# Moving the next block's projections ahead of the current block's tail in the first layer of a hybrid decoder

## The chip, the cores and the metric

The program runs on all 8 cores of one Trainium2 chip. Each core computes one prompt sequence of 2048 positions and 128 sample positions, and nothing passes between the cores. The metric is the device time of the slowest core, in microseconds (us).

## What is computed

The model has two layers; the change touches the mixer of layer 0, which has two halves. This is the reference, cut to that mixer:

```python
def sgu_mix(u, v, ln_g, ln_b, w_s, b_s):            # half A: gMLP gating in chunks of 128 positions
    vn = layer_norm(v, ln_g, ln_b)
    ...
    mixed = jnp.einsum('gts,bnsgd->bntgd', w, vc) + b_s[...]
    return u * mixed.reshape(b, l, SGU_WIDTH), ...

def retention(q, k, v, s0):                          # half B: per head, chunks of 128 positions
    ...
    def step(s, inp):
        qc, kc, vc = inp
        sc = jnp.einsum('bihd,bjhd->bhij', qc, kc) * decay
        o = (jnp.einsum('bhij,bjhe->bihe', sc, vc)
             + jnp.einsum('bihd,bhde->bihe', qc, s) * xi[None, :, :, None])
        s = s * chunk_decay[:, None, None] + jnp.einsum('bjhd,bjhe->bhde', kc * zeta[None, :, :, None], vc)
        return s, o

def even_mixer(h, ...):
    u, v, q, k, vr, gate = jnp.split(h @ w_in, EVEN_SPLITS, axis=-1)
    a_out, v_rows = sgu_mix(jax.nn.gelu(u), jax.nn.gelu(v), ln_g, ln_b, w_s, b_s)
    q, k = rotary(q, ...), rotary(k, ...) * (RET_DK ** -0.5)
    o, s = retention(q, k, vr, s0)
    o = o * lax.rsqrt(jnp.mean(o * o, axis=-1, keepdims=True) + EPS)
    b_out = o * jax.nn.silu(gate)
    return jnp.concatenate([a_out, b_out], axis=-1) @ w_out, ...
```

The rest (window attention, cross attention, MLP, the norms between) is computed by both kernels with the same instructions.

## The kernel before, in words

Activations lie with the model dimension on the 128 partitions. The 2176 positions of a core are worked in five blocks (`BLKS`): four prompt blocks of 512 positions and one sample block of 128. H holds the normed activations of all blocks, X the residual. There is no scheduler: every engine executes its instructions in the order in which the Python code emits them, and helpers (L201 for a group of matmuls, L206 for ScalarE, L209, L213 and L217 for VectorE or GpSimd) add semaphore waits for the tiles they read and write. So the order of the Python text is the order in each queue. The eight PSUM banks ps0 to ps7 are handed out in turn by `kb.ps()`; `hold=True` keeps a bank out of the turn until `kb.pfree`, which acts on the turn only. A matmul into a bank that was handed out again still waits until the last reader of the bank is done.

**Half A** (gMLP), for each block: the u projection (8 groups of 8 matmuls) with a Gelu of each group into GU; then four chunks of 128 positions in a pipeline of depth 2 (v projection, Gelu, layer norm on VectorE and GpSimd, the spatial matmuls, and AO = GU times their result on VectorE); then the output projection of AO by Wo (8 groups of 8), each group added to X.

**Half B** (retention), for each of four heads and each block: the q and k projections (4 groups of 8 matmuls of 512 columns, each pair rotated by VectorE into t1 and t2 with the table `tab`, which SP loads, and added by GpSimd into QK); the v projection (4 groups of 8 matmuls of 256 columns, copied to Vt by ScalarE); for the four chunks a score matmul (masked by VectorE into scT4) and a transposing matmul (copied to kTM4 by ScalarE); the gate projection (2 groups of 8, Silu on ScalarE into SG); the state updates; the output projection of the block before (`pending`); and the outputs of the four chunks, each in a held bank of its own. Then comes what is called the norm tail below: squares of the outputs on ScalarE (osq), eight norm matmuls into one bank (pn), Ln and Exp on ScalarE (r24, behind a load of their activation table), SGr = SG times r24 on GpSimd, and four products BO on VectorE, which read the outputs' banks. The last prompt block projects its own BO at once, the sample block runs other code. Tiles tab, QK, Vt and SG exist once, so a block's values are overwritten by the next block's.

Of the kernel before, what the change touches and what calls it, by code (L numbers as in the profile page):

```python
# [8 lines left out]
BF16 = mybir.dt.bfloat16  # L9
AF = mybir.ActivationFunctionType  # L10
# [7 lines left out]
BLKS = [(0, 512), (512, 512), (1024, 512), (1536, 512), (2048, 128)]  # L18
# [210 lines left out]
def build_program():  # L229
# [148 lines left out]
    def layer0_mixer():  # L378
        norm_all(0)
        wprefetch()  # L380
        with ExitStack() as sc:
# [18 lines left out]
            Wv, Wvt = wuse(1)  # L400
            Wo, Wot = wuse(2)
            Wu3, Wv3, Wo3 = w3(Wu, 0, 8, 1024), w3(Wv, 0, 8, 1024), w3(Wo, 0, 8, 1024)
            for bi, (c0, n) in enumerate(BLKS):
                smp = bi == 4
                for oc in range(8):
                    pt, ptk = kb.ps()
                    kb.mm(pt[:, 0:n], [(Wu3[:, kc, oc * 128:(oc + 1) * 128], H[:, kc, c0:c0 + n]) for kc in range(8)],
                          [Wut, Ht[bi]], [ptk])
                    kb.act(GU[:, oc, 0:n], pt[:, 0:n], AF.Gelu_apprx_tanh, [ptk], [GUt])
                def sgu_chunk(bi, c0, ch, smp):  # L410
                    t0 = c0 + ch * 128
                    db = ch % 2
                    zvb, zvtb, vnbb, vnbtb = zv2[db], zvt2[db], vnb2[db], vnbt2[db]
                    st6b, sttb, mvb, mvtb = st62[db], stt2[db], mv2[db], mvt2[db]
                    pv = []
                    for hf in range(2):
                        pt, ptk = kb.ps(hold=True)
                        pv.append((pt, ptk))
                        kb.mm(pt[:, :], [(H[:, kc, t0:t0 + 128], Wv3[:, kc, hf * 512:(hf + 1) * 512]) for kc in range(8)],
                              [Wvt, Ht[bi]], [ptk])  # L420
                    yield
                    for hf in range(2):
                        pt, ptk = pv[hf]
                        kb.act(zvb[:, hf * 512:(hf + 1) * 512], pt[:, :], AF.Gelu_apprx_tanh, [ptk], [zvtb])
                        kb.pfree(pt)
                    for hf in range(2):
                        kb.op("dve", [zvtb], [sttb],
                              lambda h, hf=hf: h.bn_stats(out=st6b[:, hf, :], in_=zvb[:, hf * 512:(hf + 1) * 512]))
                    kb.op("dve", [sttb], [mvtb],
                          lambda h: h.bn_aggr(out=mvb[:, 0:2], in_=st6b[:].rearrange("p a b -> p (a b)")))  # L430
                    kb.act(mvb[:, 2:3], mvb[:, 1:2], AF.Sqrt, [mvtb], [mvtb], bias=EPS, scale=1.0)
                    kb.recip(mvb[:, 2:3], mvb[:, 2:3], [mvtb], [mvtb])
                    kb.stt(mvb[:, 3:4], mvb[:, 0:1], -1.0, mvb[:, 2:3], ALU.mult, ALU.mult, [mvtb], [mvtb])
                    kb.ts(zvb[:], zvb[:], mvb[:, 2:3], mvb[:, 3:4], ALU.mult, ALU.add, [zvtb, mvtb], [zvtb])
                    kb.tt(zvb[:], zvb[:], lng[:], ALU.mult, [zvtb, lt], [zvtb], en="pool")
                    if smp:
                        kb.tt(zvb[:], zvb[:], lnb[:], ALU.add, [zvtb, lt], [zvtb], en="pool")
                        kb.dma("sp", o_sguv, zvb[:], [zvtb], [])
                        kb.copy(vnbb[:], zvb[:], [zvtb], [vnbtb])
                    else:  # L440
                        kb.tt(vnbb[:], zvb[:], lnb[:], ALU.add, [zvtb, lt], [vnbtb], en="pool")
                    yield
                    pA, pAt = kb.ps(hold=True)
                    pB, pBt = kb.ps(hold=True)
                    for oc in range(8):
                        g = oc // 2
                        pp, ppt = (pA, pAt) if oc < 4 else (pB, pBt)
                        wsel = wst[:, (4 + g) if smp else g, :]
                        brow = (bsS if smp else bsP)[0:1, g * 128:(g + 1) * 128]
                        kb.mm(pp[:, (oc % 4) * 128:(oc % 4 + 1) * 128],  # L450
                              [(vnbb[:, oc * 128:(oc + 1) * 128], wsel), (onerow, brow)],
                              [vnbtb, wstt, Ct], [ppt])
                    yield
                    kb.tt(AO[:, 0:4, ch * 128:(ch + 1) * 128], GU[:, 0:4, ch * 128:(ch + 1) * 128],
                          pA[:, :].rearrange("p (a b) -> p a b", a=4), ALU.mult, [GUt, pAt], [AOt])
                    kb.tt(AO[:, 4:8, ch * 128:(ch + 1) * 128], GU[:, 4:8, ch * 128:(ch + 1) * 128],
                          pB[:, :].rearrange("p (a b) -> p a b", a=4), ALU.mult, [GUt, pBt], [AOt])
                    kb.pfree(pA)
                    kb.pfree(pB)

                kb.pipeline([sgu_chunk(bi, c0, ch, smp) for ch in range(n // 128)], 2)
                for oc in range(8):
                    pt, ptk = kb.ps()
                    kb.mm(pt[:, 0:n], [(Wo3[:, kc, oc * 128:(oc + 1) * 128], AO[:, kc, 0:n]) for kc in range(8)],
                          [Wot, AOt], [ptk])
                    xadd(oc, c0, n, pt, ptk, bi)
# [12 lines left out]
        with ExitStack() as sc:  # L479
# [12 lines left out]
            scT4 = kb.sb(sc, "scT4", [128, 4, 128], BF16)  # L492
            kTM4 = kb.sb(sc, "kTM4", [128, 4, 128], BF16)
            Sb5 = kb.sb(sc, "Sb5", [128, 5, 256], BF16)
            osq2 = kb.sb(sc, "osq2", [128, 2, 2, 128], BF16)
            BO2 = kb.sb(sc, "BO2", [128, 2, 2, 512], BF16)
            scT4t, kTM4t = [Tok() for _ in range(4)], [Tok() for _ in range(4)]
            Sb5t = [Tok() for _ in range(5)]
# [1 line left out]
            r24 = kb.sb(sc, "r24", [128, 512], F32)  # L500
            SGr = kb.sb(sc, "SGr", [128, 2, 512], BF16)
            r24t, SGrt = Tok(), Tok()
            scT, kTM, osq, r2, BO = scT4[:, 0, :], kTM4[:, 0, :], osq2[:, 0], r24[:, 0:128], BO2[:, 0]
            scTt, kTMt, osqt, r2t, BOt = scT4t[0], kTM4t[0], osq2t[0], r24t, BO2t[0]
            Sbf, Sbft = Sb5[:, 0, :], Sb5t[0]

            def outproj(hd, bi, c0, n, BOb, BObt):
# [6 lines left out]
            for hd in range(4):  # L514
# [5 lines left out]
                kb.op("dve", [], [S32t], lambda h: h.memset(S32[:], 0.0))  # L520
                kb.op("dve", [], [Sb5t[0]], lambda h: h.memset(Sb5[:, 0, :], 0.0))
                pending = None
                for bi, (c0, n) in enumerate(BLKS):
                    smp = bi == 4
                    kb.dma("sp", tab[:, :, 0:n], d_rt0[hd, :, :, c0:c0 + n], [], [tabt])
                    for qk in range(2):
                        pa, pat = kb.ps()
                        pb, pbt = kb.ps()
                        kb.mm(pa[:, 0:n], [(Wh3[:, kc, qk * 256:qk * 256 + 128], H[:, kc, c0:c0 + n]) for kc in range(8)],
                              [Wht, Ht[bi]], [pat])  # L530
                        kb.mm(pb[:, 0:n], [(Wh3[:, kc, qk * 256 + 128:qk * 256 + 256], H[:, kc, c0:c0 + n]) for kc in range(8)],
                              [Wht, Ht[bi]], [pbt])
                        kb.tt(t1[:, 0:n], pa[:, 0:n], tab[:, 2 * qk, 0:n], ALU.mult, [pat, tabt], [t1t])
                        kb.tt(t2[:, 0:n], pb[:, 0:n], tab[:, 2 * qk + 1, 0:n], ALU.mult, [pbt, tabt], [t2t])
                        kb.tt(QK[:, qk, 0:n], t1[:, 0:n], t2[:, 0:n], ALU.add, [t1t, t2t], [QKt], en="pool")
                    for ch in range(n // 128):
                        t0 = c0 + ch * 128
                        pt, ptk = kb.ps()
                        kb.mm(pt[:, 0:256], [(H[:, kc, t0:t0 + 128], Wh3[:, kc, 512:768]) for kc in range(8)],
                              [Wht, Ht[bi]], [ptk])  # L540
                        kb.copy(Vt[:, ch, :], pt[:, 0:256], [ptk], [Vtt], en="act")

                    def gate_proj():
                        for ec in range(2):
# [5 lines left out]
                    if not smp:  # L550
# [29 lines left out]
                        for ch in range(nch):  # L580
# [4 lines left out]
                            for ec in range(2):  # L585
                                kb.mm(po[:, ec * 128:(ec + 1) * 128],
                                      [(Vt[:, ch, ec * 128:(ec + 1) * 128], scT4[:, ch, :]),
                                       (Sb5[:, g % 5, ec * 128:(ec + 1) * 128], QK[:, 0, cs])],
                                      [Vtt, scT4t[ch], Sb5t[g % 5], QKt], [pot])
                        pn, pnt = kb.ps(hold=True)  # L590
                        for pr in range(2):
                            for ch in (2 * pr, 2 * pr + 1):
                                po, pot = POs[ch]
                                ob = ch % 2
                                kb.act(osq2[:, ob].rearrange("p a b -> p (a b)"), po[:, 0:256], AF.Square, [pot], [osq2t[ob]])
                            for ch in (2 * pr, 2 * pr + 1):
                                ob = ch % 2
                                kb.mm(pn[:, ch * 128:(ch + 1) * 128], [(o256, osq2[:, ob, ec, :]) for ec in range(2)], [osq2t[ob], Ct], [pnt])
                        kb.act(r24[:], pn[:, :], AF.Ln, [pnt], [r24t], bias=cf[:, EPSC:EPSC + 1], scale=1.0)
                        kb.pfree(pn)  # L600
                        kb.act(r24[:], r24[:], AF.Exp, [r24t], [r24t], scale=-0.5)
# [652 lines left out]
```

How the kernel before makes its waits and increments, by code:

```python
    def sync(self, e, deps):  # L124
        for d in deps:
            if d is None:
                continue
            s, v = d
            if s.owner is e:
                if e.name == "pe":
                    continue
                if s.base + v < e.n - 1:
                    continue
            if e.seen.get(s, 0) >= v:
                continue
            e.h.wait_ge(s.h, v)
            e.seen[s] = v
# [19 lines left out]
    def op(self, en, reads, writes, fn):  # L157
        e = self.eng[en]
        self.sync(e, self._deps(reads, writes))
        ins = fn(e.h)
        d = self.tick(e)
        ins.then_inc(d[0].h, 1)
        self._update(d, reads, writes)
# [1 line left out]
    def dma(self, q, out, in_, reads, writes):  # L165
        e = self.eng[q]
        ring = self.rings[q]
        s = ring[self.ri[q] % len(ring)]
        self.ri[q] += 1
        deps = self._deps(reads, writes)
        if s.count:
            deps.append((s, s.count))
        self.sync(e, deps)
        e.h.dma_start(out=out, in_=in_).then_inc(s.h, 16)
        s.count += 16
        self._update((s, s.count), reads, writes)
```

## Time and profile before

| | us |
|---|---|
| median of 2 runs (3973.34 to 3975.45) | 3974.4 |
| the profiled execution | 3971.67 |
| its span on the slowest core (core 1) | 3970.1 |
| spans of the other cores | 3935.4 to 3968.7 |
| PE busy (67% of the span) | 2641.1 |
| VectorE busy (36%) | 1447.8 |
| ScalarE busy (24%) | 943.9 |
| GpSimd busy (9%) | 339.6 |

In the profile PE is TensorE, DVE is VectorE, ACT is ScalarE, POOL is GpSimd and SP the engine that issues most transfers. Busy shares are means over the whole span. Half A runs from about 100 to 512 us, half B from 512 to about 1262 us. PE's clock has two levels, 1.2 and 2.4 GHz; the profile prints the granted clock as a share, 0.50 for the first and 1.00 for the second.

### The profile page before, as it was taken

How to read it: one execution, taken by the hardware profiler on the slowest of the kernel's cores; microseconds unless marked ns; L12 is line 12 of the kernel's file. 1: busy time of each engine (PE TensorE's matmuls, PEld its weight loads, DVE VectorE, ACT ScalarE, POOL GpSimd, SP SyncE). 2: the span in 40 equal slices, each digit the busy share in tenths (PEclk: the TensorE clock that was granted, in tenths of full speed). 3: DMA queues.
4: the chain of work that ended last, by engine and by line, in shares of the span. 5: the costliest groups of instructions: out<-in, count | busy, mean ns of one | idle time of the engine just before them, and what ended most of it. 6: DMA issues, size and time to landing. Idle time of an engine off the chain costs nothing.

```text
span 3970.1 us, 49932 instructions; the slowest of 8 cores (3935.4 to 3970.1 us)
## 1 busy us (share of the span) xinstructions
PE 2641.1 (67%) x16873; PEld 1449.2 (37%) x16873; DVE 1447.8 (36%) x2710; ACT 943.9 (24%) x1720; POOL 339.6 (9%) x352
## 2 busy tenths in 40 slices
PE   0467756657472378588888576666663775888883
PEld 0123333323241233244444255555552332444441
DVE  0322224233333212455555432332232224555554
ACT  1222213223232232311111212222332332111112
POOL 0121211111110011000000001111110110000000
PEclk9677877777696699799999788888876997999996
DMA  6400041231304364211112130000024552121102
GB/s 174 77 0 1 0 101 39 84 77 55 89 33 100 77 93 68 50 22 25 41 22 43 22 74 6 4 4 6 4 55 95 87 75 43 22 43 22 22 1 90
DMA packets 115524, 193.00 MB, mean 49 GB/s; under 512 B 3532, under 2 KB 84428, under 8 KB 110668
## 3 DMA queue, kind: packets, MB, share of 16 engines
q0 software_dynamic: 60080, 116.08, 17.0%
q1 hardware_dynamic: 55196, 73.72, 6.0%
q8 instruction: 142, 2.33, 0.2%
q14 instruction: 106, 0.87, 0.1%
HBM read 278.86 MB, written 27.00 MB: 77 GB/s over the span
## 4 chain that ended last, share of the span: by engine, by line
PE 55%; ACT 12%; DVE 10%; DMA 10%; issue 7%; POOL 5%; DVEq 1%; ACTq 0%; POOLq 0%; SPq 0%
PE ps L201 54%; ACT sb_sq L206 2%; POOL sb_QTc L209 2%; ACT sb_r L206 2%; DVE sb_hid L209 1%; DMA rets<-sb_st 1%; DVE sb_H L217 1%; DVE sb_AT L209 1%; ACT sb_rr L206 1%; ACT L206 1%; DMA sb_WR<-wslots 1%; DMA sb_wst<-wst 1%; DMA memk<-sb_kvo 1%; DVE sb_X L209 1%; ACT sb_E L206 1%
## 5 line engine op out<-in xcount | busy, mean ns | idle before, releaser
L201 PE MATMUL ps<-sb_H,sb_WR 128*128 128x512 bf16 (+2 forms) x5920 | 1054.0, 338 | 168.8 <-SPq L191 105.6
L201 PEld LDWEIGHTS ps<-sb_H,sb_WR 128*128 128x128 bf16 x5920 | 549.7, 101 | 627.6 <-issue 223.3
L209 DVE TENSOR_TENSOR sb_X<-sb_X,ps 128x512 f32<-128x512 f32 (+1 forms) x920 | 559.3, 608 | 399.9 <-PE ps L201 368.8
L201 PE MATMUL ps<-sb_hid,sb_WR 128*128 128x512 bf16 (+1 forms) x2560 | 483.4, 347 | 134.4 <-DVE sb_hid L209 134.4
L206 ACT ACTIVATE sb_r<-ps 128x512 f32<-128x512 f32 (+1 forms) x324 | 171.9, 531 | 926.2 <-PE ps L201 918.7
L201 PEld LDWEIGHTS ps<-sb_hid,sb_WR 128*128 128x128 bf16 x2560 | 224.6, 98 | 393.3 <-issue 166.5
L209 DVE TENSOR_TENSOR sb_hid<-sb_r 128x512 bf16<-128x512 f32 (+1 forms) x320 | 196.0, 612 | 324.6 <-ACT sb_r L206 320.0
L201 PE MATMUL ps<-sb_sq,sb_cbf 128*128 128x512 bf16 (+1 forms) x280 | 105.8, 557 | 268.5 <-ACT sb_sq L206 268.5
L217 DVE SCALAR_TENSOR_TENSOR sb_H<-sb_X,sb_cf,sb_rs 128x512 bf16<-128x512 f32 (+1 forms) x240 | 161.1, 671 | 214.5 <-ACT sb_rs L206 192.6
L201 PE MATMUL ps<-sb_AT,sb_WR 128*128 128x512 bf16 (+2 forms) x1088 | 192.0, 345 | 46.1 <-DVE sb_AT L209 46.1
L209 DVE TENSOR_TENSOR sb_AT<-ps,sb_rr 64x128 bf16<-64x128 f32 x272 | 78.5, 288 | 275.9 <-ACT sb_rr L206 210.9
L968 PE MATMUL ps<-sb_cbf 128*128 128x256 bf16 x272 | 92.6, 352 | 126.6 <-POOL sb_QTc L209 125.2
L206 ACT ACT_TABLE_LOAD x76 | 97.5, 1283 | 296.4 <-PE ps L201 239.3
L201 PEld LDWEIGHTS ps<-sb_AT,sb_WR 128*128 128x128 bf16 x1088 | 112.5, 107 | 124.9 <-issue 53.4
L201 PEld LDWEIGHTS ps<-sb_sq,sb_cbf 128*128 128x128 bf16 x280 | 34.0, 137 | 339.5 <-issue 339.2
L206 ACT ACTIVATE sb_Ee<-ps 128x512 bf16<-128x512 f32 x136 | 76.5, 594 | 332.2 <-PE ps L976 330.9
L201 PE MATMUL ps<-sb_WR,sb_H 128*128 128x256 bf16 (+1 forms) x952 | 149.7, 315 | 0.7 <-DVE sb_t L217 0.7
L174 POOL DMA_DIRECT2D sb_WR<-wslots x36 | 19.5, 542 | 1527.4 <-PE ps L201 1262.4
L209 DVE TENSOR_TENSOR sb_AT<-ps,sb_rden 128x512 bf16<-128x512 f32 x64 | 44.3, 692 | 271.5 <-ACT sb_Eb L206 132.4
L209 POOL TENSOR_TENSOR sb_QTc<-sb_t 64x256 bf16<-64x256 f32 (+1 forms) x144 | 99.2, 689 | 478.6 <-DVE sb_t L217 331.1
L206 ACT ACTIVATE sb_sq<-sb_X 128x4096 bf16<-128x4096 f32 (+1 forms) x35 | 108.3, 3093 | 111.2 <-DMA sb_X<-xT 64.4
L217 DVE SCALAR_TENSOR_TENSOR sb_t<-ps,sb_cf,sb_tb 128x256 f32<-128x256 f32 (+1 forms) x180 | 77.1, 465 | 134.2 <-POOL sb_QTc L209 81.2
(135 smaller groups left out, 2515.6 us busy)
## 6 DMA issues: line engine op xcount, KB each, us to landing
sb_WR<-wslots POOLq DMA_DIRECT2D x36, 2048.0 KB, 14.9
sb_tab<-rt SPq DMA_DIRECT2D x16, 1024.0 KB, 5.5
sb_KbT<-cmkT POOLq DMA_DIRECT2D x32, 512.0 KB, 6.3
sb_Vb<-cmv POOLq DMA_DIRECT2D x32, 512.0 KB, 7.7
sb_X<-xT SPq DMA_DIRECT2D x4, 2048.0 KB, 21.8
sb_st<-state SPq DMA_DIRECT2D x8, 1024.0 KB, 5.9
rets<-sb_st SPq DMA_DIRECT2D x8, 1024.0 KB, 9.8
yT<-sb_yo SPq DMA_DIRECT2D x4, 2048.0 KB, 6.9
```

The lines of the kernel that those rows point to most:

```text
L174: e.h.dma_start(out=out, in_=in_).then_inc(s.h, 16)
L201: ins = h.matmul(out, l, r, start=(i == 0), stop=(i == n - 1))
L206: self.op("act", reads, writes, lambda h: h.activation(out=out, in_=in_, func=func, **kw))
L209: self.op(en, reads, writes, lambda h: h.tensor_tensor(out=out, in0=a, in1=b, op=op))
L217: lambda h: h.scalar_tensor_tensor(out=out, in0=a, scalar=s, in1=b, op0=op0, op1=op1))
L968: h.matmul(pS[:, e2 * 256:(e2 + 1) * 256], ident, mask, start=True, stop=False, skip_group_check=True)
```

## The change

In half A the u projection becomes a function. That of the next block is emitted after the chunk pipeline and ahead of the output projection of the current block. In half B the q/k projection and the v projection become two functions. For prompt blocks 0 to 2 (`bi < 3`) those of the next block are emitted inside the norm tail of the current one: q/k behind the four squares and ahead of the norm matmuls, v behind the norm matmuls and ahead of Ln. The squares get four buffers (osq4) where there were two. The first block of each head and the sample block call both functions where they stood before.

```diff
-            for bi, (c0, n) in enumerate(BLKS):
-                smp = bi == 4
+            def uproj(bi):
+                c0, n = BLKS[bi]
                 for oc in range(8):
...
+            uproj(0)
+            for bi, (c0, n) in enumerate(BLKS):
+                smp = bi == 4
...
                 kb.pipeline([sgu_chunk(bi, c0, ch, smp) for ch in range(n // 128)], 2)
+                if bi + 1 < len(BLKS):
+                    uproj(bi + 1)
                 for oc in range(8):
...
-            osq2 = kb.sb(sc, "osq2", [128, 2, 2, 128], BF16)
+            osq4 = kb.sb(sc, "osq4", [128, 4, 2, 128], BF16)
+            osq4t = [Tok() for _ in range(4)]
...
-                for bi, (c0, n) in enumerate(BLKS):
-                    smp = bi == 4
+
+                def p0_qk(bi, hd=hd, Wh3=Wh3, Wht=Wht):
+                    c0, n = BLKS[bi]
                     kb.dma("sp", tab[:, :, 0:n], d_rt0[hd, :, :, c0:c0 + n], [], [tabt])
...
+                def p0_v(bi, Wh3=Wh3, Wht=Wht):
+                    c0, n = BLKS[bi]
                     for ch in range(n // 128):
...
+                p0_qk(0)
+                p0_v(0)
+                for bi, (c0, n) in enumerate(BLKS):
+                    smp = bi == 4
+                    if smp:
+                        p0_qk(bi)
+                        p0_v(bi)
...
+                        for ch in range(nch):
+                            po, pot = POs[ch]
+                            kb.act(osq4[:, ch].rearrange("p a b -> p (a b)"), po[:, 0:256], AF.Square, [pot], [osq4t[ch]])
+                        if bi < 3:
+                            p0_qk(bi + 1)
                         pn, pnt = kb.ps(hold=True)
-                        for pr in range(2):
-                            for ch in (2 * pr, 2 * pr + 1):
-                                po, pot = POs[ch]
-                                ob = ch % 2
-                                kb.act(osq2[:, ob].rearrange("p a b -> p (a b)"), po[:, 0:256], AF.Square, [pot], [osq2t[ob]])
-                            for ch in (2 * pr, 2 * pr + 1):
-                                ob = ch % 2
-                                kb.mm(pn[:, ch * 128:(ch + 1) * 128], [(o256, osq2[:, ob, ec, :]) for ec in range(2)], [osq2t[ob], Ct], [pnt])
+                        for ch in range(nch):
+                            kb.mm(pn[:, ch * 128:(ch + 1) * 128], [(o256, osq4[:, ch, ec, :]) for ec in range(2)], [osq4t[ch], Ct], [pnt])
+                        if bi < 3:
+                            p0_v(bi + 1)
                         kb.act(r24[:], pn[:, :], AF.Ln, [pnt], [r24t], bias=cf[:, EPSC:EPSC + 1], scale=1.0)
```

**ScalarE, from the gate of one prompt block to the copies of the next** (SG is Silu of the gate, Sb the state in bf16, osq the squares, r Ln and then Exp of the norm, Vt the v copies, kTM the transposed keys). Before:

```order
L206 ACTIVATE sb_SG<-ps 128x512 x2
L206 ACTIVATE sb_Sb<-sb_S 128x256 x4
L206 ACTIVATE sb_osq<-ps 128x256 x4
L206 ACTIVATE sb_r<-ps,sb_cf 128x512
L206 ACTIVATE sb_r<-sb_r 128x512
L206 ACTIVATE sb_Vt<-ps 128x256 x4
L206 ACTIVATE sb_kTM<-ps 128x128 x4
```

In the changed kernel:

```order
L206 ACTIVATE sb_Sb<-sb_S 128x256 x4
L206 ACTIVATE sb_osq<-ps 128x256 x4
L206 ACTIVATE sb_Vt<-ps 128x256 x4
L206 ACTIVATE sb_r<-ps,sb_cf 128x512
L206 ACTIVATE sb_r<-sb_r 128x512
L206 ACTIVATE sb_kTM<-ps 128x128 x4
L206 ACTIVATE sb_SG<-ps 128x512 x2
```

The four Vt copies of the next block stand ahead of Ln and Exp, where they stood behind them.

**TensorE, from block 0 to block 1 of head 0** (sb_H or sb_WR against 512 columns is q/k, against 256 columns v; osq is the norm, QK the scores, cbf with QK the transposes). The outputs of block 0 lie in ps5, ps6, ps7 and ps0 in both kernels. Before:

```order
L201 MATMUL ps1<-sb39_osq2,sb6_cbf 128x128 x8
L201 MATMUL ps2<-sb2_H,sb4_WR1 128x512 x8
L201 MATMUL ps3<-sb2_H,sb4_WR1 128x512 x8
L201 MATMUL ps4<-sb2_H,sb4_WR1 128x512 x8
L201 MATMUL ps5<-sb2_H,sb4_WR1 128x512 x8
L201 MATMUL ps6<-sb4_WR1,sb2_H 128x256 x8
L201 MATMUL ps7<-sb4_WR1,sb2_H 128x256 x8
L201 MATMUL ps0<-sb4_WR1,sb2_H 128x256 x8
L201 MATMUL ps1<-sb4_WR1,sb2_H 128x256 x8
L201 MATMUL ps2<-sb27_QK 128x128
L201 MATMUL ps3<-sb6_cbf,sb27_QK 128x128
L201 MATMUL ps4<-sb27_QK 128x128
```

In the changed kernel:

```order
L201 MATMUL ps1<-sb2_H,sb4_WR1 128x512 x8
L201 MATMUL ps2<-sb2_H,sb4_WR1 128x512 x8
L201 MATMUL ps3<-sb2_H,sb4_WR1 128x512 x8
L201 MATMUL ps4<-sb2_H,sb4_WR1 128x512 x8
L201 MATMUL ps1<-sb39_osq4,sb6_cbf 128x128 x8
L201 MATMUL ps2<-sb4_WR1,sb2_H 128x256 x8
L201 MATMUL ps3<-sb4_WR1,sb2_H 128x256 x8
L201 MATMUL ps4<-sb4_WR1,sb2_H 128x256 x8
L201 MATMUL ps2<-sb4_WR1,sb2_H 128x256 x8
L201 MATMUL ps3<-sb27_QK 128x128
L201 MATMUL ps4<-sb6_cbf,sb27_QK 128x128
L201 MATMUL ps5<-sb27_QK 128x128
```

The q/k groups passed the norm matmuls. The score and transpose matmuls that stood in ps2, ps3, ps4, ps5, and so on, now begin in ps3 and ps4, and the third to sixth of the eight fall on ps5, ps6, ps7 and ps0.

**VectorE at the same place** (BO2 is the product that reads an output's bank, t1 and t2 the rotation, scT4 the masked scores). Before:

```order
L209 TENSOR_TENSOR sb40_BO2<-ps5,sb42_SGr 128x2x128
L209 TENSOR_TENSOR sb40_BO2<-ps6,sb42_SGr 128x2x128
L209 TENSOR_TENSOR sb40_BO2<-ps7,sb42_SGr 128x2x128
L209 TENSOR_TENSOR sb40_BO2<-ps0,sb42_SGr 128x2x128
L209 TENSOR_TENSOR sb28_t1<-ps2,sb26_tab 128x512
L209 TENSOR_TENSOR sb29_t2<-ps3,sb26_tab 128x512
L209 TENSOR_TENSOR sb28_t1<-ps4,sb26_tab 128x512
L209 TENSOR_TENSOR sb29_t2<-ps5,sb26_tab 128x512
L209 TENSOR_TENSOR sb36_scT4<-ps2,sb6_cbf 128x128
L209 TENSOR_TENSOR sb36_scT4<-ps4,sb6_cbf 128x128
L209 TENSOR_TENSOR sb36_scT4<-ps6,sb6_cbf 128x128
L209 TENSOR_TENSOR sb36_scT4<-ps0,sb6_cbf 128x128
```

In the changed kernel:

```order
L209 TENSOR_TENSOR sb28_t1<-ps1,sb26_tab 128x512
L209 TENSOR_TENSOR sb29_t2<-ps2,sb26_tab 128x512
L209 TENSOR_TENSOR sb28_t1<-ps3,sb26_tab 128x512
L209 TENSOR_TENSOR sb29_t2<-ps4,sb26_tab 128x512
L209 TENSOR_TENSOR sb40_BO2<-ps5,sb42_SGr 128x2x128
L209 TENSOR_TENSOR sb40_BO2<-ps6,sb42_SGr 128x2x128
L209 TENSOR_TENSOR sb40_BO2<-ps7,sb42_SGr 128x2x128
L209 TENSOR_TENSOR sb40_BO2<-ps0,sb42_SGr 128x2x128
L209 TENSOR_TENSOR sb36_scT4<-ps3,sb6_cbf 128x128
L209 TENSOR_TENSOR sb36_scT4<-ps5,sb6_cbf 128x128
L209 TENSOR_TENSOR sb36_scT4<-ps7,sb6_cbf 128x128
L209 TENSOR_TENSOR sb36_scT4<-ps1,sb6_cbf 128x128
```

The rotation of the next block passed the four BO products; the masked scores did not.

## Rows read from the trace of the kernel before

**Rows 1.** Cores: us from first to last instruction, granted TensorE clock.

```profile
core 1: 3970.1 us, clock 0.838
```

**Rows 2.** Page, part 4: the chain that ended last, shares by engine.

```profile
PE 55%; ACT 12%; DVE 10%; DMA 10%; issue 7%; POOL 5%; DVEq 1%; ACTq 0%; POOLq 0%; SPq 0%
```

**Rows 3.** TensorE's waits, 545.5 to 1270 us: who waited <- for whom: total us, times, longest.

```profile
PE ps L201 <- ACT sb_osq L206: 107.9, 36, 23.0
PE ps L201 <- DVE sb_BO L209: 47.3, 8, 7.3
```

**Rows 4.** The same for 100 to 545 us (gMLP).

```profile
PE ps L201 <- DVE sb_AO L209: 5.6, 5, 1.1
```

**Rows 5.** TensorE in order of time: start, us, instructions [idle before <- releaser]; one transition.

```profile
597.07 0.31 PE L201 MATMUL ps<-sb_QK,sb_Sb 128*128 128x128 bf16 x1
598.11 0.59 PE L201 MATMUL ps<-sb_osq,sb_cbf 128*128 128x128 bf16 x4 [0.72 <-ACT sb_osq L206]
599.10 0.65 PE L201 MATMUL ps<-sb_osq,sb_cbf 128*128 128x128 bf16 x4 [0.41 <-ACT sb_osq L206]
599.55 8.97 PE L201 MATMUL ps<-sb_H,sb_WR 128*128 128x512 bf16 x32
608.36 3.66 PE L201 MATMUL ps<-sb_WR,sb_H 128*128 128x256 bf16 x32
612.77 0.22 PE L201 MATMUL ps<-sb_QK 128*128 128x128 bf16 x1 [0.76 <-POOL sb_QK L209]
613.85 0.38 PE L201 MATMUL ps<-sb_H,sb_WR 128*128 128x512 bf16 x1
```

**Rows 6.** ScalarE in the same transition.

```profile
598.57 0.66 ACT L206 ACTIVATE sb_osq<-ps 128x256 bf16<-128x256 f32 x2 [0.44 <-PE ps L201]
599.83 1.28 ACT L206 ACT_TABLE_LOAD   x1 [0.60 <-PE ps L201]
601.91 0.63 ACT L206 ACTIVATE sb_r<-sb_r 128x512 f32<-128x512 f32 x1
612.16 0.39 ACT L206 ACTIVATE sb_Vt<-ps 128x256 bf16<-128x256 f32 x1 [0.49 <-PE ps L201]
```

**Rows 7.** GpSimd in the same transition.

```profile
602.68 2.13 POOL L209 TENSOR_TENSOR sb_SGr<-sb_SG,sb_r 128x1024 bf16<-128x1024 bf16 x1 [21.25 <-ACT sb_r L206]
```

**Rows 8.** VectorE in the same transition.

```profile
604.92 2.01 DVE L209 TENSOR_TENSOR sb_BO<-ps,sb_SGr 128x256 bf16<-128x256 f32 x4 [7.84 <-POOL sb_SGr L209]
606.85 1.28 DVE L209 TENSOR_TENSOR sb_t<-ps,sb_tab 128x512 f32<-128x512 f32 x2
613.09 1.05 DVE L209 TENSOR_TENSOR sb_scT<-ps,sb_cbf 128x128 bf16<-128x128 f32 x4 [2.05 <-PE ps L201]
```

**Rows 9.** TensorE: one covered output projection, then the four behind an uncovered norm tail.

```profile
617.73 3.62 PE L201 MATMUL ps<-sb_BO,sb_WR 128*128 128x512 bf16 x16
669.19 6.50 PE L201 MATMUL ps<-sb_BO,sb_WR 128*128 128x512 bf16 x16 [7.32 <-DVE sb_BO L209]
850.35 6.37 PE L201 MATMUL ps<-sb_BO,sb_WR 128*128 128x512 bf16 x16 [7.32 <-DVE sb_BO L209]
1030.50 5.06 PE L201 MATMUL ps<-sb_BO,sb_WR 128*128 128x512 bf16 x16 [7.32 <-DVE sb_BO L209]
1210.17 5.68 PE L201 MATMUL ps<-sb_BO,sb_WR 128*128 128x512 bf16 x16 [7.32 <-DVE sb_BO L209]
```

**Rows 10.** Stretches: us, busy of PE, PEld, DVE, ACT, POOL, granted clock, DMA share, GB/s.

```profile
565.80:572.70 6.90, 5.73 (x23) 2.20 (x22) 0.28 (x1) 4.23 (x8) 1.11 (x1) 0.51 0.00 0
669.20:675.00 5.80, 5.80 (x14) 2.01 (x15) 3.79 (x6) 0.00 (x0) 0.00 (x0) 0.50 0.35 122
```

**Rows 11.** ScalarE in the gMLP: two table switches.

```profile
257.81 0.20 ACT L206 ACTIVATE sb_mv<-sb_mv 128x1 f32<-128x1 f32 x1
258.03 1.28 ACT L206 ACT_TABLE_LOAD   x1
259.32 1.29 ACT L206 ACTIVATE sb_zv<-ps 128x512 f32<-128x512 f32 x2
```

More of the change, by code:

```diff
@@ L494, in layer0_mixer @@
             Sb5 = kb.sb(sc, "Sb5", [128, 5, 256], BF16)
-            osq2 = kb.sb(sc, "osq2", [128, 2, 2, 128], BF16)
+            osq4 = kb.sb(sc, "osq4", [128, 4, 2, 128], BF16)
+            osq4t = [Tok() for _ in range(4)]
+            osq2 = osq4
             BO2 = kb.sb(sc, "BO2", [128, 2, 2, 512], BF16)
@@ L502, in layer0_mixer @@
             r24t, SGrt = Tok(), Tok()
-            scT, kTM, osq, r2, BO = scT4[:, 0, :], kTM4[:, 0, :], osq2[:, 0], r24[:, 0:128], BO2[:, 0]
-            scTt, kTMt, osqt, r2t, BOt = scT4t[0], kTM4t[0], osq2t[0], r24t, BO2t[0]
+            scT, kTM, osq, r2, BO = scT4[:, 0, :], kTM4[:, 0, :], osq4[:, 0], r24[:, 0:128], BO2[:, 0]
+            scTt, kTMt, osqt, r2t, BOt = scT4t[0], kTM4t[0], osq4t[0], r24t, BO2t[0]
             Sbf, Sbft = Sb5[:, 0, :], Sb5t[0]
```

## The prediction

> **What bounds the kernel now.** I read the cores first: core 1 is the slowest, 3970.1 us at a mean granted clock of 0.838 [rows 1]. Its profiled execution took 3971.7 us, so 1.6 us lie around the span, and the median of the runs shown, 3974.4, is 2.7 us above it. The chain that ended last is TensorE (PE) for 55% [rows 2], so I went on with PE's waits in the two stages that the change touches. In the gMLP, PE waits for AO five times, 5.6 us in all [rows 4]. In the retention stage the waits that bear on the change are those for the squares (osq), 107.9 us in 36, most of it in the sample blocks, and for BO, 47.3 us in 8 [rows 3].
>
> Then I read one transition from a prompt block to the next on each engine; there are twelve (4 heads, 3 transitions). The last output matmul starts at 597.07, four norm matmuls each follow a wait of 0.72 and 0.41 us for squares, and the next block's q/k projection starts at 599.55 [rows 5]. The norm tail begins on ScalarE at 599.83 with a table load, and goes through Ln, Exp (601.91), SGr on GpSimd (602.68) to the four BO products on VectorE, which end at 604.92 + 2.01 = 606.93: 7.10 us [rows 6 to 8]. The reader is to see that these 7.10 us cost PE nothing: the q/k projection runs from 599.55 to 608.36, the v projection to 612.02, and the next score matmul waits 0.76 us only [rows 5].
>
> **The change part by part.**
>
> *Squares.* From 597.07 to the q/k start at 599.55 are 2.48 us, 0.1 of it the output matmul itself (half-clock matmuls of 128 columns). The 2.4 us go, since q/k now needs nothing from the squares. The eight norm matmuls come back behind q/k: four take 0.45 us here (599.10 to 599.55), at half clock, so eight cost about 0.45 us at the full clock that the end of q/k has reached. Gain 1.95 us per transition; no less than 1.1 (the two waits) and no more than 2.4. The squares themselves then lie under q/k. The rotation on VectorE and GpSimd's QK adds lie under q/k and v. SP loads the next table once the rotation has read `tab`, now earlier, and a whole block ahead of its use; I cost that at nothing, and the move past GpSimd's SGr likewise, since both QK adds end before Ln is due.
>
> *Norm tail.* Here the cover goes. ScalarE has the four Vt copies ahead of Ln, and the last ends 0.53 us behind the v projection (612.16 + 0.39 against 612.02) [rows 5, 6]. That ScalarE and VectorE do not pass a waiting instruction is what the trace suggests: VectorE took t1 at 606.85, behind BO, although it was idle before BO and the first q group was complete by then [rows 8]. So the tail of 7.10 us starts 0.53 us behind the v projection. What is late next: of the eight score and transpose matmuls the first two find free banks; the third to sixth go to the banks of the block's own outputs, which BO has still to read, and the masks scT4 stand behind BO on VectorE. The gate projection needs the first score's bank, so the first scT4: 1.05 / 4 = 0.26 us [rows 8], and some 0.2 us of passing signals (612.55 Vt end to 612.77 is the nearest gap). From the end of v to the gate: 0.53 + 7.10 + 0.26 + 0.2 = 8.1 us, where it is 613.85 - 612.02 = 1.83 now [rows 5]. Loss 6.3 us per transition, with PE idle for about 6.
>
> *Clock.* What follows such a wait can be read: the last prompt block of each head already has its tail uncovered. PE waits 7.32 us for BO and then needs 6.50, 6.37, 5.06 and 5.68 us for 16 matmuls of 512 columns that take 3.62 when covered [rows 9]; in the first of the four the granted clock is 0.50 (1.2 GHz) over the 5.8 us from 669.2 to 675.0 [rows 10]. The gate projection is also 16 matmuls of 512 columns, behind nearly the same wait. Loss 2.9, 2.75, 1.4 or 2.1 us, mean 2.3, which I take as the nearest rows; ends 1.4 and 2.9, and zero if the clock holds. The q/k projection runs at half clock at its start already (0.51 from 565.8 to 572.7 [rows 10]) because of the sparse outputs ahead of it, and I leave that as it is; without the pauses for squares it might begin lower or longer, at most 0.5 us.
>
> Sum per transition: -1.95 + 6.3 + 2.3 = +6.65, times twelve +79.8 us.
>
> *Table load, by row and by page.* The chain holds one table load, now directly behind a Vt copy instead of behind a wait. The row for a load directly behind an activation: Sqrt ends at 258.01, the load starts at 258.03 and the next Gelu at 259.32, so the load costs 1.28 us and nothing else [rows 11]; I use that. The Trainium skill, page "ScalarE: Activation LUTs", section "What ACT_TABLE_LOAD costs", gives about 1283 ns for the load, as here, plus about 1380 ns for a drain at every switch. By the page the tail would be an estimated 1.38 us longer, twelve times 16.6 us; the rows show no such drain.
>
> *Last block of each head.* Its second pair of squares waited 0.44 us for the first norm matmuls [rows 6]; with four buffers it need not, and its tail is on the path: 4 x 0.42 = 1.7 us gained.
>
> *gMLP.* Of five waits of 1.12 us for AO four now lie under the u projection [rows 4]: 4.5 us at most, 2.2 if the clock rises at the same instant and the time gained is time at half clock. I take 3.3. The Gelus of GU then stand ahead of the output projection, and are done by the next v projection; VectorE's additions to X move under the v projection, where VectorE has nothing until the Gelus of v. I cost these at nothing.
>
> Total: 79.8 - 1.7 - 3.3 = +74.8 us. On the profiled execution 4046.5, on the median **4049 us**.
>
> **The rivals.** A difference of 2%, about what a measurement of this kernel can tell from no change, is 79.5 us: from 3894.9 to 4053.9 counts as the same, so the forecast lies just inside.
>
> - *The tail stays covered* (not slower). If Ln, Exp and SGr got done under the v projection, only the gains would be left: 12 x 1.95 + 1.7 + 3.3 = 28 us, 3946 us. It decides whether the tail starts at least 5.8 us sooner than the last Vt copy lets it. For it: ScalarE is only 24% busy. Against it: the copies' place in the queue, and the order on VectorE [rows 8]. Chance 0.05. The Trainium skill, page "PSUM — Partial Sum Buffer", section "Engine vs sequencer instructions", calls the ScalarE and VectorE queues strict FIFO, which speaks against this rival as the row does.
> - *The half clock is dearer.* The gate always costs the 2.9 of the first head and q/k 0.5 more: 12 x (-1.95 + 6.3 + 3.4) - 5 = +88, 4062 us. For it: two of four rows are near 2.9; against it the other two. Chance 0.25.
> - *The half clock is cheaper.* The clock holds through the wait, or returns at once: 12 x (-1.95 + 6.3) - 5 = +47, 4021 us; with the 1.4 of the third head 4038. For it: the new wait is about 1 us shorter, and broken by two matmuls. Chance 0.15.
> - *A drain ahead of the table load* appears where none did: 1.38 us more per transition is 16.6 us, 4065 us. Chance 0.04.
>
> The remaining 0.51 is the forecast, 4038 to 4060 by the ends of its terms.
>
> **How the numbers follow.** The predicted time is the forecast's. The range runs from 4021 (clock cheap) to 4068 (clock dear, with 6 us for the terms I cost at nothing); outside it are the covered tail and a little of each side. Slower by over 2% (above 4053.9): the dear clock, the drain and a tenth of the forecast, 0.34. Faster by over 2% would need 79 us of gain where 28 are to be had: 0.01. Within 2%: 0.65.
>
> **What would show it.** Right: in each of the twelve transitions PE idle some 6 us for BO behind the second score-stage matmul, PE's wait for BO up from 47 us in 8 to about 120 us in 20 or more; Ln starting 1.3 us behind the last Vt copy; the gate projection at 5 to 6.5 us with a granted clock of 0.50, where covered ones take 3.6; q/k starting with no wait behind the last output. Wrong: Ln ahead of a Vt copy, or score matmuls that do not wait for BO; then the sum loses its 6.3. If the waits come but the gate keeps 3.6 us, the clock term failed alone.

## The result and the profile after

The changed kernel is slower. Its median is 4043.5 us (nine runs, 4030.4 to 4350.3), beside 3975.4 for the kernel before on the same chip; the ratio is 1.0159, 95% interval 1.0143 to 1.0176. Three of the nine runs, 4122.8 us and more, in which the cores of one die or of both had a lower granted clock, stay out of the ratio, as such runs do out of all comparisons below. On the 3974.4 us of the kernel before, the ratio is 63 us more, or 4037.6; 4049 was forecast, and the range was 4021 to 4068. By the bound of 2% it is no difference that counts, though the interval leaves no doubt of the sign.

The profiled execution took 4030.4 us, 58.7 more than before; the mean span of the eight cores rose by 64.2 us (3952.3 to 4016.5). First the slowest core, the chain that ended last, and TensorE's (PE's) waits from 540 to 1340 us (who waited for whom: total us, times, longest), to be read beside [rows 1 to 3]:

```profile
core 0: 4028.8 us, clock 0.835
```

```profile
PE 57%; ACT 12%; DVE 10%; DMA 10%; issue 6%; POOL 4%; DVEq 1%; ACTq 0%; POOLq 0%; SPq 0%
```

```profile
PE ps L201 <- DVE sb_BO L209: 131.7, 56, 7.7
PE ps L201 <- ACT sb_osq L206: 95.4, 8, 23.9
```

The reader sees that the mean clock hardly moved, that PE's waits for squares fell from 36 to 8, and that its waits for BO rose from 47.3 us in 8 to 131.7 in 56. In the gMLP (100 to 525 us) one wait for AO is left of five [rows 4]:

```profile
PE ps L201 <- DVE sb_AO L209: 1.0, 1, 1.0
```

One transition, in order of time (start, us, [idle before <- releaser]). PE, beside [rows 5]:

```profile
562.74 7.07 PE L201 MATMUL ps<-sb_H,sb_WR 128*128 128x512 bf16 x32
569.65 0.61 PE L201 MATMUL ps<-sb_osq,sb_cbf 128*128 128x128 bf16 x8
570.09 3.66 PE L201 MATMUL ps<-sb_WR,sb_H 128*128 128x256 bf16 x32
573.59 0.22 PE L201 MATMUL ps<-sb_QK 128*128 128x128 bf16 x1
573.64 0.22 PE L201 MATMUL ps<-sb_cbf,sb_QK 128*128 128x128 bf16 x1
579.95 0.27 PE L201 MATMUL ps<-sb_QK 128*128 128x128 bf16 x1 [6.09 <-DVE sb_BO L209]
...
581.97 6.38 PE L201 MATMUL ps<-sb_H,sb_WR 128*128 128x512 bf16 x16
588.19 0.60 PE L201 MATMUL ps<-sb_Vt,sb_kTM 128*128 128x256 bf16 x4
```

ScalarE, GpSimd and VectorE in it, beside [rows 6 to 8]:

```profile
573.90 0.38 ACT L206 ACTIVATE sb_Vt<-ps 128x256 bf16<-128x256 f32 x1 [0.49 <-PE ps L201]
574.30 1.28 ACT L206 ACT_TABLE_LOAD   x1
575.60 0.69 ACT L206 ACTIVATE sb_r<-ps,sb_cf 128x512 f32<-128x512 f32 x1
576.38 0.63 ACT L206 ACTIVATE sb_r<-sb_r 128x512 f32<-128x512 f32 x1
```

```profile
577.15 2.13 POOL L209 TENSOR_TENSOR sb_SGr<-sb_SG,sb_r 128x1024 bf16<-128x1024 bf16 x1 [5.00 <-ACT sb_r L206]
```

```profile
579.38 2.01 DVE L209 TENSOR_TENSOR sb_BO<-ps,sb_SGr 128x256 bf16<-128x256 f32 x4 [8.71 <-POOL sb_SGr L209]
581.31 0.68 DVE L209 TENSOR_TENSOR sb_scT<-ps,sb_cbf 128x128 bf16<-128x128 f32 x3
```

The q/k projection no longer waits for squares. The norm tail starts behind the last Vt copy (574.28), the third score-stage matmul waits 6.09 us for the first BO product, and the gate projection starts at 581.97, 8.22 us behind the end of v (573.75). The granted clock (the third number from the end, before the DMA share and GB/s) in two of these gates:

```profile
581.97:588.35 6.38, 6.38 (x20) 2.38 (x19) 0.31 (x2) 2.37 (x4) 0.00 (x0) 0.56 0.01 3
619.24:624.07 4.83, 4.83 (x20) 2.00 (x19) 0.45 (x2) 2.08 (x4) 0.00 (x0) 0.75 0.00 0
```

In the kernel before, the gate at 613.85 ran at 1.00 and took 3.45 us to the state product:

```profile
613.85:617.30 3.45, 3.45 (x18) 1.56 (x18) 0.29 (x2) 1.81 (x4) 0.00 (x0) 1.00 0.58 221
```

The table gives, for this kernel and for those of the next section, the mean of the twelve transitions on the slowest core, in us, read from PE's rows as above. The norm matmuls stand in the first column where they come ahead of q/k, in the second where they come behind q or q/k.

| kernel | last output to q/k | q/k start to v | v | end of v to gate | gate to state product | sum |
|---|---|---|---|---|---|---|
| before | 2.50 | 8.68 | 3.66 | 2.03 | 3.45 | 20.32 |
| changed | 0.10 | 9.04 | 3.66 | 8.16 | 5.14 | 26.10 |
| v late | 0.10 | 8.90 | 3.66 | 4.13 | 5.04 | 21.83 |
| busy | 0.09 | 8.51 | 3.66 | 8.10 | 3.45 | 23.81 |
| split | 0.10 | 8.77 | 3.66 | 0.83 | 3.45 | 16.81 |
| packed | 0.09 | 9.01 | 3.66 | 2.68 | 5.98 | 21.42 |
| four buffers | 1.97 | 8.64 | 3.66 | 2.11 | 3.45 | 19.83 |
| norm first | 2.01 | 8.29 | 3.66 | 8.24 | 5.01 | 27.21 |

The change costs 5.78 us a transition, 69 us in twelve. The gMLP and the last blocks give back some 5 and 1.4, so 63 us stand against 64.2 in the mean span. What lies outside the table, from the state product to the next last output, is the same in the kernels before and changed (10.85 and 10.80 us).

### The profile page after: what moved, and what is told of

It reads as the page before. It is cut to its first block, busy times and chain, and to the rows that moved or that the text cites. A ratio compares the mean times of both kernels' runs of the same rounds, so it can differ in the third digit from the quotient of the medians.

```text
span 4028.8 us, 49826 instructions; the slowest of 8 cores (4000.0 to 4028.8 us)
## 1 busy us (share of the span) xinstructions
PE 2654.2 (66%) x16873; PEld 1451.6 (36%) x16873; DVE 1449.1 (36%) x2710; ACT 939.5 (23%) x1720; POOL 339.6 (8%) x352
## 4 chain that ended last, share of the span: by engine, by line
PE 57%; ACT 12%; DVE 10%; DMA 10%; issue 6%; POOL 4%; DVEq 1%; ACTq 0%; POOLq 0%; SPq 0%
PE ps L201 55%; ACT sb_sq L206 2%; POOL sb_QTc L209 2%; ACT sb_r L206 2%; DVE sb_hid L209 1%; DMA rets<-sb_st 1%; DVE sb_AT L209 1%; DVE sb_H L217 1%; ACT L206 1%; ACT sb_rr L206 1%; DMA sb_WR<-wslots 1%; DMA sb_wst<-wst 1%; DVE sb_X L209 1%; DMA memk<-sb_kvo 1%; ACT sb_E L206 1%
## 5 line engine op out<-in xcount | busy, mean ns | idle before, releaser
L201 PE MATMUL ps<-sb_H,sb_WR 128*128 128x512 bf16 (+2 forms) x5920 | 1079.8, 344 | 164.2 <-SPq L191 101.2
L201 PEld LDWEIGHTS ps<-sb_H,sb_WR 128*128 128x128 bf16 x5920 | 558.6, 103 | 638.9 <-issue 249.2
```

Source lines behind the costliest of these rows:

```text
L201: ins = h.matmul(out, l, r, start=(i == 0), stop=(i == n - 1))
```

## The experiments

The theory: Ln queues behind the Vt copies on ScalarE, so the norm tail has no cover; the score banks and scT wait for BO; and behind the wait PE's clock is lower for the gate. Against it stood that moving q/k, or the norm matmuls, costs the time, and that the gate is slow for a reason other than its clock.

**v behind Ln and Exp.**

```diff
-                        if bi < 3:
-                            p0_v(bi + 1)
                         kb.act(r24[:], pn[:, :], AF.Ln, [pnt], [r24t], ...)
...
                         kb.act(r24[:], r24[:], AF.Exp, [r24t], [r24t], scale=-0.5)
+                        if bi < 3:
+                            p0_v(bi + 1)
```

> The changed kernel, except that the v projection is written behind Ln and Exp, so ScalarE takes Ln and Exp ahead of the four Vt copies; q/k stays ahead of the norm matmuls. Theory (the tail is late because Ln queues behind the Vt copies, and the gate is slow because of the wait this makes): from the end of v to the gate 3.4 to 4 us instead of 8.16, the gate to the first state product 3.5 to 4 instead of 5.14, together some 5.8 us less in each of 12 transitions, so about 70 us below the changed kernel, 3965 to 3985. Rival (moving q/k itself, or the banks that the score matmuls now fall on, cost the time, whatever order Ln and Vt have): 4020 to 4045.

Measured: ratio to before 1.0013 (0.9999 to 1.0028), so some 58 us less than the changed kernel (51 by the table). ScalarE and PE in one transition:

```profile
606.69 1.28 ACT L206 ACT_TABLE_LOAD   x1 [7.36 <-PE ps L201]
607.99 0.69 ACT L206 ACTIVATE sb_r<-ps,sb_cf 128x512 f32<-128x512 f32 x1
608.77 0.63 ACT L206 ACTIVATE sb_r<-sb_r 128x512 f32<-128x512 f32 x1
609.30 1.79 ACT L206 ACTIVATE sb_Vt<-ps 128x256 bf16<-128x256 f32 x4
```

```profile
612.34 0.22 PE L201 MATMUL ps<-sb_cbf,sb_QK 128*128 128x128 bf16 x1 [1.36 <-DVE sb_BO L209]
...
614.18 4.93 PE L201 MATMUL ps<-sb_H,sb_WR 128*128 128x512 bf16 x16
```

With ScalarE's order changed and q/k left where the change puts it, 4.03 of the 6.13 us by which v to gate had grown are gone, so they were the price of the Vt copies ahead of Ln. The other 2.1 stay (4.13 where 3.4 to 4 was expected): the norm matmuls stand behind q/k, the table load waits for them until 606.69, and only v's 3.66 us are left to cover the tail. The gate missed its figure: it kept 5.04 us, and the granted clock is low behind this shorter, broken wait too (PE busy is the first number behind the comma: 1.49 of 4.29 us ahead of it):

```profile
609.81:614.10 4.29, 1.49 (x9) 0.72 (x8) 2.02 (x7) 1.82 (x6) 1.86 (x1) 0.93 0.43 168
614.18:619.10 4.92, 4.92 (x20) 2.01 (x19) 0.41 (x3) 1.85 (x3) 0.00 (x0) 0.73 0.00 0
```

**Norm matmuls ahead of q/k again, v left ahead of Ln.**

```diff
-                        if bi < 3:
-                            p0_qk(bi + 1)
                         pn, pnt = kb.ps(hold=True)
...
                         if bi < 3:
+                            p0_qk(bi + 1)
                             p0_v(bi + 1)
```

> The changed kernel with the norm matmuls back ahead of q/k; v stays written ahead of Ln. Theory (only v's place ahead of Ln uncovers the tail): v end to gate stays at 8.2, gate at about 5.1, BO waits as in the changed kernel, and the gap comes back to about 1.95: 12 x (1.85 - 0.36) = 18 us above the changed kernel, about 4061. Rival (the late norm matmuls hold the tail up): v end to gate back under 3, time near before, 3960 to 3980.

Measured: 4048.5 and 4042.0 us, too few for an interval, and the changed kernel's lie between 4030.4 and 4046.7, so by time alone it is not shown to be slower than the changed kernel; the rival's 3960 to 3980 is out. The mean span of the cores is 4031.1 and 4029.5 us, where the changed kernel's lies between 4014.9 and 4019.5, some 13 us more; the twelve transitions of the table give the same 13 (27.21 - 26.10 = 1.11 each). PE and ScalarE:

```profile
564.36 1.20 PE L201 MATMUL ps<-sb_osq,sb_cbf 128*128 128x128 bf16 x8 [0.92 <-ACT sb_osq L206]
...
583.33 0.26 PE L201 MATMUL ps<-sb_cbf,sb_QK 128*128 128x128 bf16 x1 [6.15 <-DVE sb_BO L209]
```

```profile
577.27 0.38 ACT L206 ACTIVATE sb_Vt<-ps 128x256 bf16<-128x256 f32 x1 [0.49 <-PE ps L201]
...
578.97 0.69 ACT L206 ACTIVATE sb_r<-ps,sb_cf 128x512 f32<-128x512 f32 x1
```

The norm matmuls begin at 564.36, over ten microseconds ahead of the first Vt copy (574.60), and Ln still starts behind the last one, at 578.97. With v ahead of Ln the tail is uncovered in full, with the norm matmuls behind q/k (8.16 us from v to gate) or ahead of it (8.24).

**PE kept busy through the wait.**

```diff
+                    return pt, ptk
...
-                            p0_v(bi + 1)
+                            pf, pft = p0_v(bi + 1)
+                            kb.mm(pf[:, :], [(Wh3[:, kc % 8, 0:128], H[:, kc % 8, c0:c0 + n])
+                                             for kc in range(26)], [Wht, Ht[bi]], [pft])
```

> The changed kernel with 26 more matmuls of 512 columns behind the v projection, whose result nothing uses, so that PE works through the wait (26 x 0.216 = 5.6 us of the 6.1). Theory (the gate is slow because its clock is halved after the idle wait): the gate to the first state product back from 5.14 to about 3.5, v end to gate unchanged at 8.2 (filler included), so some 20 us less than the changed kernel, about 4023. Rival (the gate is slow for another reason, say a wait for its banks or operands): gate stays at 5.1, time at 4043 or above.

Measured: ratio 1.0088 (1.0053 to 1.0122), some 28 us less than the changed kernel, with more work in it. PE and the clock:

```profile
584.28 0.22 PE L201 MATMUL ps<-sb_QK 128*128 128x128 bf16 x1 [0.31 <-DVE sb_BO L209]
...
585.06 3.61 PE L201 MATMUL ps<-sb_H,sb_WR 128*128 128x512 bf16 x16
```

```profile
577.90:583.30 5.40, 5.39 (x25) 2.44 (x25) 0.54 (x2) 2.27 (x3) 2.14 (x1) 1.00 0.17 66
585.06:588.60 3.54, 3.54 (x19) 1.65 (x18) 0.49 (x3) 1.96 (x4) 0.00 (x0) 1.00 0.00 0
```

The wait is as long as in the changed kernel (8.10 to the gate), its operands and banks are the same, and the gate takes 3.45 us again at a granted clock of 1.00. The gate's 1.69 us are the clock's. A further 0.5 us came from a faster q/k (8.51 against 9.04), which was not foreseen.

**Other banks for the scores and the gate.**

```diff
+                        pt, ptk = kb.ps()
+                        pk, pkt = kb.ps()
                         for ch in range(nch):
...
-                            kb.mm(pt[:, 0:128], [(QK[:, 1, cs], QK[:, 0, cs])], [QKt], [ptk])
+                            kb.mm(pt[:, cs], [(QK[:, 1, cs], QK[:, 0, cs])], [QKt], [ptk])
...
+                        if bi > 0:
+                            kb.pi += 4
                         gate_proj()
```

> The changed kernel, with the four score products in one bank and the four transposes in another (eight banks before), and the gate's two banks chosen past the four that hold the block's outputs. Theory (the gate is late because its bank, and those of the scores, are read by instructions behind the four BO products): PE's six waits for BO go, the gate needs only Ln to be done, so it starts some 2.6 us behind the end of v instead of 8.16 and runs in the wait; the state product then waits for the masked scores behind BO, some 9.3 us behind v instead of 13.3, and the output projection behind it may run at half clock (up to 1.5 us more). 2.5 to 4 us less per transition, 30 to 48 us below the changed kernel, 3995 to 4013. Rival (PE needs something else of the tail, not the banks): the gate still starts 8 us behind v, no change.

Measured: ratio 1.0024 (1.0011 to 1.0037), some 54 us less than the changed kernel, a little more than expected. PE:

```profile
609.44 3.61 PE L201 MATMUL ps<-sb_H,sb_WR 128*128 128x512 bf16 x16 [2.23 <-ACT sb_r L206]
615.34 1.03 PE L201 MATMUL ps<-sb_Vt,sb_kTM 128*128 128x256 bf16 x4 [2.29 <-DVE sb_scT L209]
616.17 4.93 PE L201 MATMUL ps<-sb_BO,sb_WR 128*128 128x512 bf16 x16
```

The tail is as late as in the changed kernel, but the gate stands in the wait. What stopped it were the banks, as the prediction had it: freed of them it waits for Ln alone. The state product then waits for scT, which stands behind BO, and the output projection takes 4.93 us instead of 3.62. Little of that reaches the next block: from the state product to the next last output it is 11.28 us, where the changed kernel has 10.80.

**The four buffers alone.** On the kernel before, `osq4` and its two loops, with the norm matmuls and all projections in their old places:

```diff
-                        for pr in range(2):
-                            for ch in (2 * pr, 2 * pr + 1):
...
+                        for ch in range(nch):
+                            po, pot = POs[ch]
+                            kb.act(osq4[:, ch]..., po[:, 0:256], AF.Square, [pot], [osq4t[ch]])
+                        for ch in range(nch):
+                            kb.mm(pn[:, ch * 128:(ch + 1) * 128], [(o256, osq4[:, ch, ec, :]) ...
```

> The kernel before with the four buffers for the squares alone: all four squares, then all four norm matmuls, then q/k as before. Theory (most of the gap is ScalarE's time for the squares, which only work moved ahead can fill): the gap from the last output to q/k 2.5 to about 1.95 (four squares take 1.19 us in a row), 0.55 a transition, and 0.42 in the last block of each head: 12 x 0.55 + 4 x 0.42 = 8 us below before. Rival (the four buffers are what closes the gap, the moved projection is not needed): gap under 0.5, 25 us or more below before.

Measured: ratio 0.9961 (0.9947 to 0.9975), 10 to 21 us. PE:

```profile
602.64 1.09 PE L201 MATMUL ps<-sb_osq,sb_cbf 128*128 128x128 bf16 x8 [0.72 <-ACT sb_osq L206]
603.53 2.67 PE L201 MATMUL ps<-sb_H,sb_WR 128*128 128x512 bf16 x6
```

The gap went from 2.50 to 1.97, as expected; the rest of it needs work moved ahead. The transitions and the last blocks (0.56 us in the one read) make 12 x 0.49 + 4 x 0.56 = 8 us. The mean span of the cores says about the same, 9 us (3947.0 beside 3956.1 for the kernel before on the same chip); why the slowest core, by which the ratio goes, gains more is not shown.

**The gMLP part alone.**

```diff
-            for bi, (c0, n) in enumerate(BLKS):
-                smp = bi == 4
+            def uproj(bi):
+                c0, n = BLKS[bi]
...
+            uproj(0)
+            for bi, (c0, n) in enumerate(BLKS):
+                smp = bi == 4
...
                 kb.pipeline([sgu_chunk(bi, c0, ch, smp) for ch in range(n // 128)], 2)
+                if bi + 1 < len(BLKS):
+                    uproj(bi + 1)
```

> The kernel before with the gMLP part of the change alone (the u projection of the next block ahead of the output projection); retention as before. Theory (four of five waits for AO are covered, nothing is lost): 2 to 5.5 us faster than before, about 3971; PE's wait for AO in the gMLP one time, 1.1 us, instead of five, 5.6. Rival (the Gelus or the additions to X that changed place take the gain back, or the bank order costs): within 1 us of before or slower.

Measured: ratio 0.9984 (0.9952 to 1.0016): by time alone inconclusive. The mean span of the cores has a median of 3950.9 us where the kernel before has 3956.2. In the trace one wait for AO is left, 1.0 us, and PE's stretch from the first u projection to the last output projection is 361.2 us on the slowest core, where it is 365.6 before and 360.9 in the changed kernel.

**The projections split around the tail.** On PE q, norm matmuls, k, v; on ScalarE Ln and Exp ahead of Vt; on GpSimd SGr ahead of k's add.

```diff
                         if bi < 3:
-                            p0_qk(bi + 1)
+                            p0_qk(bi + 1, (0,))
                         pn, pnt = kb.ps(hold=True)
...
-                        if bi < 3:
-                            p0_v(bi + 1)
...
                         kb.act(r24[:], r24[:], AF.Exp, [r24t], [r24t], scale=-0.5)
+                        if bi < 3:
+                            p0_qk(bi + 1, (1,), late=True)
                         kb.tt(SGr[:], ...)
+                        if bi < 3:
+                            p0_add(bi + 1, 1)
+                            p0_v(bi + 1)
```

> The changed kernel with the next block's projections split around the norm tail: on PE q, norm matmuls, k, v; on ScalarE Ln and Exp ahead of the Vt copies; on GpSimd the QK add of q, SGr, the QK add of k. Gap for squares, osq buffers and gMLP as in the change. Theory (the gains of the change are real and only the tail's place cost): the gain of the squares gap stays, 2 us or so per transition, v end to gate back at 2 to 2.5, gate back at 3.5: 12 x 2 to 3 us plus 5 for the gMLP and 1.7 for the last blocks, 30 to 43 us below before, 3932 to 3945. Rival (VectorE's BO, which now stands behind the rotation of k, or GpSimd's add of k behind SGr, is late for the scores): v end to gate at 4 or more, time at 3965 or above.

Measured: a median of 3927.6 us, ratio 0.9865 (0.9838 to 0.9893): faster than both kernels. PE, then VectorE, in one transition:

```profile
591.42 5.30 PE L201 MATMUL ps<-sb_H,sb_WR 128*128 128x512 bf16 x16
596.56 0.61 PE L201 MATMUL ps<-sb_osq,sb_cbf 128*128 128x128 bf16 x8
597.01 3.62 PE L201 MATMUL ps<-sb_H,sb_WR 128*128 128x512 bf16 x16
600.46 3.66 PE L201 MATMUL ps<-sb_WR,sb_H 128*128 128x256 bf16 x32
604.00 0.22 PE L201 MATMUL ps<-sb_QK 128*128 128x128 bf16 x1
...
605.15 3.61 PE L201 MATMUL ps<-sb_H,sb_WR 128*128 128x512 bf16 x16
```

```profile
602.63 2.01 DVE L209 TENSOR_TENSOR sb_BO<-ps,sb_SGr 128x256 bf16<-128x256 f32 x4 [1.14 <-POOL sb_SGr L209]
604.56 0.95 DVE L209 TENSOR_TENSOR sb_scT<-ps,sb_cbf 128x128 bf16<-128x128 f32 x4
```

q hides the squares, k and v hide the tail, and no wait is left between the last output and the gate: 16.81 us where before has 20.32. Twelve times 3.51 are 42 us, and with the gMLP's 5 and the last blocks' 1.4 that is 48, inside the interval (43 to 64). The gain is larger than expected since the 2 us from v to the gate, which the kernel before pays too, went down to 0.83. There the rotation stood behind BO on VectorE (606.85 [rows 8]), and GpSimd's last QK add, which the first score waits for, behind the rotation. PE's waits for that add, in the kernel before and in the split one:

```profile
PE ps L201 <- POOL sb_QK L209: 15.4, 16, 1.9
PE ps L201 <- POOL sb_QK L209: 6.0, 4, 1.6
```

The twelve waits that are gone are those of the transitions; the four left are the sample blocks'. So in the kernel before the norm tail set the pace too: from one transition to another q/k took 7.8 to 9.1 us to v, and yet in eleven of twelve the time from the last output to the gate was 16.7 to 16.9, since the wait behind v took up the difference.

## Why the prediction was right

- *Squares*, -1.95 a transition: right. The gap lost 2.40 and q/k with the norm matmuls behind it took 0.36 more, so -2.04. The four buffers give 0.53 of the gap, the move the rest.
- *Norm tail*, +6.3: right, +6.13. Ln starts 1.3 us behind the last Vt copy, the third score matmul waits some 6 us for BO, and the two experiments that place v and the norm matmuls apart show the mechanism: Ln runs where ScalarE's order puts it. (The Trainium skill, page "PSUM — Partial Sum Buffer", section "Engine vs sequencer instructions", has that queue strictly in order; the rows agree, 575.60 behind the copies and 607.99 ahead of them.) The 8.1 us worked out were 8.16; the 1.83 of the transition that was read is 2.03 in the mean of twelve. Two details were off. The last 0.46 of the 8.1 were given to scT and its signals; in the trace the gate follows the score-stage matmuls without a pause, and these wait for the BO products one by one (579.95 to 581.97), so that this piece came out is luck. And the tail did cost PE something before: its BO products held up the rotation, and with it the first score (0.76 us in the transition that was read). The sum is not touched by that, since it sets out from the measured 1.83.
- *Clock*, +2.3: the mechanism is right, the size was too large: +1.69 (from 1.22 to 2.77). It was taken as the mean of four output projections behind 7.3 us of waiting [rows 9]; the gate paid mostly what the cheaper two of them did. The granted clock over the gate is 0.66 to 0.75 in eleven of the twelve and 0.56 in the dearest, not the 0.50 that was to be seen: the clock comes back within the gate. Twelve times 0.61 are 7 of the 10.4 us by which the transitions were overestimated (79.8 against 69.4); the rest is the tail's base and the squares.
- *q/k left as it is*: right in the mean (the projection by itself takes 8.84 us before, 8.76 after).
- *Last block*, -1.7: 9.64 us from the last output to the output projection in head 0, 10.00 before, and 1.4 us less over the four heads.
- *gMLP*, -3.3: too small. On the slowest cores the stretch lost 4.7 us, and the first q/k starts 5.3 us earlier in the mean of the cores, above the end of 4.5 that was given. The mistake was the discount: the waits were taken at 3.3 in case half of the time gained was time at half clock, and they went whole (5.6 us to 1.0 on the slowest cores, 6.0 to 1.0 in the mean). Time at a low clock hardly changed: before, the output projection stood behind the chunk pipeline's small matmuls and ran slowly, and now the u projection does. The second block before, then the same place and the output projection of the changed kernel:

```profile
301.95:317.95 16.00, 16.00 (x64) 6.77 (x65) 4.81 (x7) 0.00 (x0) 0.00 (x0) 0.86 0.00 0
301.80:316.80 15.00, 15.00 (x65) 6.56 (x65) 0.69 (x1) 5.46 (x8) 0.00 (x0) 0.92 0.00 1
316.82:330.60 13.78, 13.78 (x65) 6.23 (x64) 4.82 (x7) 0.60 (x1) 0.00 (x0) 1.00 0.00 1
```

  In this block the slow projection is 1 us shorter than it was, in others it is longer; over the five blocks u and output projections take 131.9 us before and 131.7 after on the slowest cores.
- *Rivals*: the covered tail did not come (Ln never passed a Vt copy), nor did the drain (load at 574.30 behind a copy that ends at 574.28, Ln 1.30 us later). The dearer half clock (2.9) is out. Of the cheaper one the case at 1.4 us (4038) came near: 1.69 lies between it and the 2.3 of the forecast, and the time, 1.0159 x 3974.4 = 4037.6, is all but its figure, since the gMLP's larger gain came on top.

The two larger errors had the same sign, so the forecast does not owe its place to one cancelling the other: the clock was put too dear (7 us) and the gMLP's gain too small (2 us). They are most of the 11 us by which the forecast lies above the measured time.

## What to carry to other kernels

Before work is pulled ahead of a tail, look at what each engine's queue puts in front of the tail: a projection moved ahead on TensorE brings the copies of its results out of PSUM along, and these stood ahead of Ln on ScalarE. Split the moved work so that each piece covers one latency (q the squares, k and v the norm) and keep the tail's own instructions first on their engines. A tail with no cover also costs less when the work behind it gets banks that the tail does not read (some 54 of the 63 us here).

## What was not expected of the hardware

The clock's price for the gate hardly follows the length of the wait: behind 8.16 us from v to gate it is 1.69 us in the mean, and 1.22 to 2.77 behind nearly equal waits (8.08 to 8.45); behind 4.13 us, broken by single matmuls, it is 1.59; behind 2.03 us in the kernel before it is nothing, at a granted clock of 1.00. And a sparse stretch does not always lower the clock at once: the first q/k projection of the changed kernel that follows outputs ran at 1.00 and took 7.07 us, the next at 599.09 took 8.12, at 0.87; the gate behind the first was the dearest of the twelve.
